# A four-layer hybrid trunk on eight cores: the order of additions, norms and sums at the seams of MLP and mixer

## The diff under test

At the end of an MLP, VectorE does the additions of the last unit before the norm of tile 1, and the matmul and the inverse root of that norm's statistic move from unit 30 to unit 31; in the last layer the same holds for the final norm of tile 1. At the end of mixer A, GpSimd's sum for the MLP's norm of tile 0 moves to between the last two weight loads of the mixer, the sum for tile 1 to behind the load of the MLP's first w1 block, and the statistic of tile 1 from behind output chunk 6 to behind chunk 7. In layer 1 (mixer B) the sum for tile 1 moves behind the loads of the MLP's first three blocks.

```diff
@@ pe_mlp
-            if i in (29, 30):
-                pe_stat_sum(pe, ("n", l + 1, i - 29) if l < 3 else ("f", 3, i - 29))
+            if i in (29, 31):
+                pe_stat_sum(pe, ("n", l + 1, (i - 29) // 2) if l < 3 else ("f", 3, (i - 29) // 2))
             pe_w2(pe, l, i)
@@ pe_mixer_a, o_part
-                if tt == 3 and dc in (4, 6):
-                    pe_stat_sum(pe, ("m", l, dc // 2 - 2))
+                if tt == 3 and dc in (4, 7):
+                    pe_stat_sum(pe, ("m", l, dc // 7))
@@ act_mlp
-            if i in (29, 30):
-                act_norm_inv(act, ("n", l + 1, i - 29) if l < 3 else ("f", 3, i - 29))
+            if i in (29, 31):
+                act_norm_inv(act, ("n", l + 1, (i - 29) // 2) if l < 3 else ("f", 3, (i - 29) // 2))
@@ dve_mlp
-            if i in (30, 31):
-                dve_after(dve, l, i - 30)
+            if i == 30:
+                dve_after(dve, l, 0)
             for dc in range(KC):
                 dve_add(dve, ("w2", l, i, dc), dc, tt, xv(l, fb))
+        dve_after(dve, l, 1)
         dve_after(dve, l, 2)
         dve_after(dve, l, 3)
@@ pool_mlp
             load(pool, ("w1", l, fb), dram["m_w1"][l, fb])
+            if fb == 0 and l % 3 == 0:
+                sum_squares(pool, ("m", l, 1))
+            if fb == 1 and l == 1:
+                sum_squares(pool, ("m", l, 1))
@@ pool_mixer_a
                     load(pool, ("wo", l, tt, dp, h), w_out[dp, h])
                     if (dp, h) == (3, 0) and tt < 2 and (l == 0 or tt):
                         sum_squares(pool, ("n", l, tt + 2))
-        sum_squares(pool, ("m", l, 0))
-        sum_squares(pool, ("m", l, 1))
+                    if (dp, h) == (3, 0) and tt == 3:
+                        sum_squares(pool, ("m", l, 0))
```

## What the kernel has to compute

```python
def rmsnorm(x, g):
    y = x * lax.rsqrt(jnp.mean(x * x, axis=-1, keepdims=True) + EPS)
    return y * g

def channel_mlp(h, w1, w2):
    return jnp.square(jax.nn.relu(h @ w1)) @ w2

for i in range(DEPTH):                 # DEPTH = 4
    h = rmsnorm(x, norm_mix[i])
    x = x + (mixer_a, mixer_b, mixer_c)[i % 3](h, ...)
    x = x + channel_mlp(rmsnorm(x, norm_mlp[i]), m_w1[i], m_w2[i])
return rmsnorm(x, norm_final)
```

## Where the time went without the edit

| | before |
|---|---|
| time, median of 3 runs (lowest to highest) | 3375.24 us (3373.42 to 3375.82) |
| profiled execution: its own time | 3375.84 us |
| profiled execution: span of the slowest core (all cores) | 3374.5 us (3359.1 to 3374.5) |
| mean granted TensorE clock of the cores, share of full speed | 0.969 to 0.972 |
| busy: TensorE (PE) / VectorE (DVE) / ScalarE (ACT) / GpSimd (POOL) | 96% / 63% / 29% / 15% |
| chain that ended last: TensorE / VectorE / DMA / issue / GpSimd | 89% / 3% / 3% / 2% / 2% |

### Profiler output for the unedited kernel

One profiled execution on the slowest core, in us unless ns is written; L12 is line 12 of the kernel. 1 busy time (PEld: TensorE's weight loads), 2 busy tenths in 40 slices (PEclk: granted clock), 3 DMA queues, 4 the chain that ended last, 5 costly groups with the idle time before them and its releaser, 6 DMA issues.

```text
span 3374.5 us, 46098 instructions; the slowest of 8 cores (3359.1 to 3374.5 us)
## 1 busy us (share of the span) xinstructions
PE 3223.8 (96%) x15276; PEld 1507.4 (45%) x15581; DVE 2126.4 (63%) x3101; ACT 980.5 (29%) x1541; POOL 501.5 (15%) x548
## 2 busy tenths in 40 slices
PE   7999999999998899999898799999999999999998
PEld 3444444444443344444355344444444444444443
DVE  5856643656668766665666765556776575466656
ACT  3423322311133331112326531113422232321113
POOL 1121112200023320001222220002101211310001
PEclk8999999999999999999986999999999999999998
DMA  9987986212216632221214121222669879521112
GB/s 178 186 146 132 162 142 112 42 29 51 51 20 103 108 58 38 50 38 26 38 20 82 24 53 26 38 51 38 115 121 165 134 138 150 91 50 32 29 29 100
DMA packets 80052, 269.47 MB, mean 80 GB/s; under 512 B 4688, under 2 KB 6864, under 8 KB 79824
## 3 DMA queue, kind: packets, MB, share of 16 engines
q0 software_dynamic: 68704, 247.49, 42.8%
q1 hardware_dynamic: 11120, 19.01, 1.9%
HBM read 505.57 MB, written 8.39 MB: 152 GB/s over the span
## 4 chain that ended last, share of the span: by engine, by line
PE 89%; DVE 3%; DMA 3%; issue 2%; POOL 2%; ACT 1%; DVEq 0%; POOLq 0%; ACTq 0%; SPq 0%
PE bank L356 26%; PE bank L369 26%; PE bank L429 10%; PE bank L419 9%; PE bank L449 8%; PE bank L544 3%; POOL sqsum L1217 1%; PE bank L486 1%; PE bank L438 1%; DMA a_uT<-a_w_s 1%; DMA ring<-m_w 1%; PE bank L513 1%; PE bank L590 1%; DVE hTp L880 1%; PE bank L557 1%
## 5 line engine op out<-in xcount | busy, mean ns | idle before, releaser
L887 DVE TENSOR_TENSOR xT<-bank,xT 128x512 f32<-128x512 f32 x1152 | 782.5, 689 | 373.9 <-PE bank L449 204.0
L369 PE MATMUL bank<-m_aT,ring 128*128 128x512 bf16 x4016 | 899.5, 379 | 4.2
L658 ACT ACTIVATE m_aT<-m_rl 128x512 bf16<-128x512 f32 x512 | 321.7, 629 | 1326.0 <-DVE m_rl L920 1326.0
L920 DVE SCALAR_TENSOR_TENSOR m_rl<-bank,m_rs 128x512 f32<-128x512 f32 x512 | 353.1, 691 | 527.2 <-PE bank L356 513.3
L369 PEld LDWEIGHTS bank<-m_aT,ring 128*128 128x128 bf16 x4096 | 400.6, 98 | 483.6 <-issue 1.4
L356 PE MATMUL bank<-m_hT,ring 128*128 128x512 bf16 x2004 | 450.4, 380 | 10.4 <-DMA ring<-m_w 6.0
L356 PE MATMUL bank<-hTp,ring 128*128 128x512 bf16 x2007 | 450.0, 379 | 2.1
L429 PE MATMUL bank<-hTp,ring 128*128 128x512 bf16 x1494 | 353.8, 379 | 2.0
L419 PE MATMUL bank<-ring,hTp 128*128 128x512 bf16 x1504 | 341.0, 386 | 11.9 <-DMA ring<-a_w_in 7.3
L449 PE MATMUL bank<-a_uT,ring 128*128 128x512 bf16 x1504 | 336.6, 382 | 2.8 <-DMA ring<-a_w_out 1.0
L356 PEld LDWEIGHTS bank<-m_hT,ring 128*128 128x128 bf16 x2048 | 200.4, 98 | 251.9 <-issue 12.1
(11 more groups left out here) (117 smaller groups left out, 2096.1 us busy)
## 6 DMA issues: line engine op xcount, KB each, us to landing
ring<-a_w_in POOLq DMA_DIRECT2D x96, 1024.0 KB, 14.7
ring<-m_w POOLq DMA_DIRECT2D x64, 1024.0 KB, 8.3
ring<-a_w_out POOLq DMA_DIRECT2D x64, 768.0 KB, 8.4
ring<-b_w_in POOLq DMA_DIRECT2D x8, 1024.0 KB, 9.0
ring<-b_w_out POOLq DMA_DIRECT2D x8, 1024.0 KB, 10.2
out<-xT SPq DMA_DIRECT2D x16, 512.0 KB, 3.5
xT<-x SPq DMA_DIRECT2D x6, 1024.0 KB, 64.4
ring<-c_w_in POOLq DMA_DIRECT2D x4, 1024.0 KB, 8.6
```

The lines of the kernel that those rows point to most:

```text
L369: mm = pe.e.matmul(bk[:], lhsT=w[:, fc, dc * 128:(dc + 1) * 128], rhs=m_aT[i % 2][:, fc, :], start=(fc == 0), stop=(fc == 3))
L658: act.e.activation(out=m_aT[i % 2][:, fc, :], in_=m_rl[fc % 2][:], func=AF.Square).then_inc(*up("hidden", ("aT", l, i, fc)))
L887: dve.e.tensor_tensor(out=xs(dc, tt), in0=bank(use)[:], in1=xs(dc, tt), op=ALU.add).then_inc(*up("x_sum", ("x", dc, tt, v), ("drained", use)))
L920: dve.e.scalar_tensor_tensor(out=m_rl[fc % 2][:], in0=bank(("w1", l, i, fc))[:], scalar=0.0, in1=m_rstd[tt], op0=ALU.max, op1=ALU.mult).th ...
```

## Measured

The kernel now needs 1.6% less time.

| | before | after |
|---|---|---|
| time, median | 3375.24 us | 3321.15 us |
| ratio to before, 95% interval | | 0.984 (0.9827 to 0.9853) |
| profiled execution: its own time | 3375.84 us | 3321.23 us |
| span, slowest core (all cores) | 3374.5 us (3359.1 to 3374.5) | 3319.9 us (3313.9 to 3319.9) |
| mean granted TensorE clock of the cores | 0.969 to 0.972 | 0.976 to 0.979 |

The times leave out runs in which one die was disturbed at a lower clock; one such run among five has the changed kernel at 3954.09 us. The kernel became 54 us faster, 1.6%.

A forecast was written before the change was run, and what follows sets the result against it. TensorE, busy 96% of the span, was taken as the bound. Gains of 30 us, about 16 of waits, 5 of clock and 1 to 2 at the end sum to some 52, less a few: 3326 us, range 3314 to 3346.

The forecast's parts named there:

- At each seam from MLP to mixer the additions free the banks in time: At three MLP-to-mixer seams, additions ahead of the second norm remove waits of 7.6, 7.6 and 7.5 us; about 30 us in all.
- The stall costs clock: In 14 us after an MLP-to-mixer stall starts, 16 matmuls run at mean clock 0.63, losing some 2.7 us.
- The seams from mixer to MLP give 16 us of waits and 5 of clock: Moving GpSimd's sums removes A-layer waits of 4.9 and 5.2 us and first-weight waits of 6.0 us, plus lost clock.
- One to two microseconds at the end of the program: At the program's end, norms of the second, third and fourth tile queue on VectorE, so only 1 to 2 us gained.
- A few microseconds off the sum of 52 us, for stalls that come up later: Deduction of a few us: VectorE's norm still overlaps GpSimd's sums and starts the mixer's evictions no earlier.
- The way to the other side: Delayed norm and sums stall TensorE inside mixer and at MLP's first unit, 10 us each; near 3385 us; slower: 0.03.

## Review

### Why the prediction was right

The main cause: TensorE, busy 96% of the span, had stood at six seams between mixer and MLP, because VectorE and GpSimd did the work it waited for (the additions that free PSUM's banks, sums, weight loads) behind work that could wait. The change reorders them, and with each wait of some 5 to 8 us went a stretch at a low clock. With the additions put ahead of the norm alone the kernel took 3345.2 us, with GpSimd's sums moved alone 3352.9 us, with both 3321.15 us, from 3375 us.

- *At each seam from MLP to mixer the additions free the banks in time, for about 10 us a seam, 30 in all.* Right in mechanism and in the sum. VectorE did a norm of 9.86 us ahead of the additions that drain PSUM's banks, and the mixer's first matmul stood 7.6 us. In the changed kernel it follows at once, and this reordering alone gave 29.5 us. The first two MLPs lost 7.1 us each (450.7 to 443.6), the third 6.9. The rest came at the mixers' entries, and was not the 2.7 us at each that was forecast: 1.9 us in mixer B (147.7 to 145.8), 1.5 in mixer C (241.5 to 240.0) and 5.2 in layer 3's mixer A (537.9 to 532.7). So the total fits better than its parts.
- *The stall costs clock.* Right, and shown by switching it on and off. With the sums moved but the wait of 7.6 us kept, the granted clock was 0.63 in the 14 us from the start of the wait, and 18 matmuls took 6.19 us, 2.3 us more than at 0.216 us each. Without the wait the clock was 1.00. From one matmul's start to the next it was 0.43 us behind the wait and 0.216 us otherwise. The Trainium skill, "TensorE: Matmul & The Clock Gate", section "What's actually happening", names two levels, 1.2 and 2.4 GHz; the trace agrees, with those two spacings.
- *The seams from mixer to MLP give 16 us of waits and 5 of clock.* Right for the slowest core: moving the sums alone gave 21.7 us. The first sum, which TensorE had waited 4.9 us for, is now ready 4.4 us ahead of its matmul (545.9 against 550.3 us), and the first w1 block is issued ahead of the second sum instead of behind both. Part of this is a gain of the slowest core only. Before, four cores waited 3.9 to 6.0 us for the MLPs' weights and the other four 1.2 to 1.5 us; after, none did, and the cores' spans lie within 6.0 us in place of 15.4. By the whole change the median core gained 48.9 us, the slowest 54.6.
- *One to two microseconds at the end of the program.* This did not come out in the changed kernel. From the last w2 matmul to the end the median core took 23.5 us as before; with the reordering alone it took 22.2, the gain that was forecast, and with the last layer's end put back as before the kernel took 3322.4 us, no clear difference. The forecast saw the norms of three tiles queue on VectorE, but not that three tiles of output then leave together: on the slowest core VectorE is done 17.0 us behind the last w2 matmul in place of 19.5, and the outputs end 6.75 us behind VectorE in place of 3.5.
- *A few microseconds off the sum of 52 us, for stalls that come up later.* This step failed. No new stall above 0.4 us appeared at a seam on any core, and the full sum, 52 us, was nearer to the measured 54 than the 49 that were forecast. VectorE's delayed norm had room: it ended 9.2 us into mixer B, whose first tile takes TensorE 14 us.
- *The way to the other side, waits inside the mixers and at the MLP's first unit of 10 us or more.* It did not happen: the norm had the room just told, and at the end of layer 0's mixer A the two sums were ready 4.4 and 9.3 us ahead of their matmuls.

The prediction didn't ask whether the later statistic was needed. It was not: with the statistic of the second norm left at its old unit the kernel took 3321.56 us, and the MLPs were 0.5 us shorter.

### What to carry to other kernels

At a seam, look for the instruction of a helper engine that frees what the busiest engine needs next, and put it ahead of work that is needed only a tile later. Here a wait of 5 to 8 us at a seam cost another 1.5 to 5 us in clock. An engine that both computes and issues loads should issue a load as soon as its slot is free, and put sums with slack behind it. At the program's end, look at the outputs as well: here 2.5 us saved on VectorE ahead of them gave 0.2 to 1.3 us, since the outputs ended later behind it.

### What the runs showed of the hardware

- The length of a wait did not settle alone what it cost in clock. On the slowest core a wait of 3.4 us for the weights of MLP 1 before the change left the granted clock at 1.00 (75 matmuls busy 16.37 of the 16.52 us behind it). On core 3 a wait of 2.9 us at the same place was followed by 5 us at a mean clock of 0.66, with 17 matmuls in them. Around the waits of 7.6 and 4.9 us the mean clock was 0.63 (14 us from the start of the wait) and 0.86 (24 us from its end).
- Eight norm instructions of VectorE from SBUF took 5.38 us with GpSimd idle and 9.86 us beside GpSimd's sums, while VectorE's additions out of PSUM kept their pace (0.61 us each in a run). At 5.38 us the banks would have come free 4.5 us sooner, so by this estimate the wait of 7.6 us would have been some 3; no run tried it. The Trainium skill, "SBUF — State Buffer", section "Who interferes with whom", has VectorE and GpSimd share a pair of ports by an exclusive lock; these rows agree in that the norm slowed and the additions did not, but no row shows a lock.
- With three tiles' outputs leaving in one stretch, the core's DMA engines moved 330 GB/s at a share of 1.05 in 9 us of it, and the last output ended 6.75 us behind VectorE's last norm in place of 3.5.
